# First pointwise layer of a convolution module in blocks of value columns with their gate columns; GpSimd's share of the taps spread over all tile pairs

### What does this kernel compute?

```python
CONV_K = 31
def conformer_conv(h, w_pw1, b_pw1, w_dw, b_dw, ln_g, ln_b, w_pw2, b_pw2):
    a = h @ w_pw1 + b_pw1                  # 1024 -> 2048
    val, gate = jnp.split(a, 2, axis=-1)
    x = val * jax.nn.sigmoid(gate)
    x = lax.conv_general_dilated(          # depthwise, causal, 31 taps
        x, w_dw[:, None, :].astype(x.dtype), window_strides=(1,),
        padding=[(CONV_K - 1, 0)], dimension_numbers=('NWC', 'WIO', 'NWC'),
        feature_group_count=C_WIDTH) + b_dw
    x = jax.nn.silu(layernorm(x, ln_g, ln_b))
    return x @ w_pw2 + b_pw2
```

### What does the change do?

The columns of the first pointwise layer are laid out anew: each of four blocks has 256 value columns and their 256 gate columns, and each block is turned and gated by itself, two tiles at a time, in the middle of the next block's products. GpSimd takes 4, 6, 6 and 6 taps of the four tile pairs; TensorE takes 8 instead of 10 for tiles 6 and 7. For tiles 0 and 1 VectorE starts without GpSimd's sum and adds it in after eight taps (`join`). GpSimd makes the lower parts of units 51 and 52 after its last tap. VectorE's remaining lower parts (units 49 and 50) and the gating of later tiles are put between taps.

```diff
@@ -58,11 +58,11 @@
 MAX_ITEMS = 12
 
 def pe_taps(c):
-    return 11 if c < 6 else 10
+    return (11, 11, 11, 8)[c // 2]
 
 
 def pool_taps(c):
-    return (0, 8, 5, 6)[c // 2]
+    return (4, 6, 6, 6)[c // 2]
 
 
 def first_diag(c):
@@ -71,14 +71,16 @@
 
 def pool_steps(c):
 
-    return sum(2 * pool_taps(b) for b in range(2, c, 2))
+    return sum(2 * pool_taps(b) for b in range(0, c, 2))
 
 
 def dve_steps(c):
 
-    return sum(CONV_K - pe_taps(b) - pool_taps(b) for b in range(c))
-
-
+    return sum(CONV_K - pe_taps(b) - pool_taps(b) for b in range(c)) + min(c, 2)
+
+
+POOL_JOINS = 8
+POOL_UNITS = range(U_PW2, U_PW2 + 2)
 DIAGS = 8
 WARM_HEAD = 8, 4
 WARM_NORM = 6, 16
@@ -224,7 +226,7 @@
         ffn_lo = [sem("ffn_lo0"), sem("ffn_lo1")]
         ffn_down0 = sem("ffn_down0")
         h_ffn = sem("h_ffn")
-        val_copied, gatec_copied, vg_turned = sem("val_copied"), sem("gatec_copied"), sem("vg_turned")
+        vg_copied, vg_turned = sem("vg_copied"), sem("vg_turned")
         sig_done, glu_done, conv_step = sem("sig_done"), sem("glu_done"), sem("conv_step")
         diag_set, diag_used, conv_merged = (sem(n) for n in ("diag_set", "diag_used", "conv_merged"))
         pool_step = sem("pool_step")
@@ -269,7 +271,11 @@
 
         def vg_bank(c):
 
-            return 5 if c == 4 else c % 4
+            return 2 + c % 2
+
+        def pw1_half(b):
+
+            return (gated, act_tmp)[b % 2]
 
         def wait(e, s, value):
 
@@ -350,7 +356,7 @@
                 step[0] += 1
                 return step[0]
 
-            for c0 in range(2, KT, 2):
+            for c0 in range(0, KT, 2):
                 pool.wait_ge(glu_done, c0 + 2)
                 for c in (c0, c0 + 1):
                     k = pe_taps(c0)
@@ -367,6 +373,11 @@
                     added, made = step[0], following
                     pool.wait_ge(pool_step, added)
             assert step[0] == pool_steps(KT)
+            for u in POOL_UNITS:
+                pool.wait_ge(hi_split, u + 1)
+                pool.wait_ge(lo_split, u)
+                pool.tensor_tensor(w_lo[:, ring_slot(u), :], raw_at(raw_slot[u]), w_hi[:, ring_slot(u), :].bitcast(F32),
+                                   ALU.subtract).then_inc(lo_split, 1)
             for b in [0] + list(range(EXPERTS, MAX_ITEMS - 1)):
                 pool.dma_start(y_rows[b * P:(b + 1) * P, :], y_out[:, :]).then_inc(zero_rows_in if b else y_rows_in, 16)
             for t in range(TT):
@@ -561,25 +572,22 @@
                     act.activation(diags[:, q % DIAGS, :], ident, ACT.Copy,
                                    scale=par[:, C_W_DW + c * CONV_K + k:C_W_DW + c * CONV_K + k + 1]).then_inc(diag_set, 1)
 
-            for j in range(2):
-                u0 = U_PW1 + 4 * j
-                act.wait_ge(w_used, u0 + 2)
-                wait(act, vg_turned, 4 * j)
+            for b in range(4):
+                act.wait_ge(w_used, U_PW1 + 2 * b + 2)
+                wait(act, vg_turned, 2 * (b - 1))
                 for t in range(TT):
-                    act.activation(gated[:, t, :], bank[4 + t][:, :], ACT.Copy, scale=rstd(t)).then_inc(val_copied, 1)
-                splits(u0 + 2 + RING)
-                if j == 1:
-                    diagonals(range(DIAGS))
-                act.wait_ge(w_used, u0 + 4)
-                for t in range(TT):
-                    act.activation(act_tmp[:, t, :], bank[6 + t][:, :], ACT.Copy, scale=rstd(t)).then_inc(gatec_copied, 1)
-                for c in range(4 * j, 4 * j + 4):
+                    act.activation(pw1_half(b)[:, t, :], bank[4 + 2 * (b % 2) + t][:, :], ACT.Copy, scale=rstd(t)).then_inc(vg_copied, 1)
+                if b < 3:
+                    splits(U_PW1 + 2 * b + 1 + RING)
+                for c in (2 * b, 2 * b + 1):
                     act.wait_ge(vg_turned, c + 1)
                     wait(act, glu_done, c - 3)
                     act.activation(sig[:, c % 4, :], bank[vg_bank(c)][:, SEQ:2 * SEQ], ACT.Sigmoid,
                                    bias=par[:, C_B_PW1 + 8 + c:C_B_PW1 + 9 + c]).then_inc(sig_done, 1)
-                if j == 0:
-                    splits(u0 + 4 + RING)
+                if b < 2:
+                    splits(U_PW1 + 2 * b + 2 + RING)
+                if b == 2:
+                    diagonals(range(DIAGS))
             diagonals(range(DIAGS, first_diag(KT)))
             act.dma_start(act_tmp[0:1, :, :].rearrange("p t s -> p (t s)"), b_pw2).then_inc(b_pw2_in, 16)
             splits(TRUNK_UNITS)
@@ -741,6 +749,8 @@
 
             def split_unit(u):
                 dve.wait_ge(hi_split, u + 1)
+                if u - 1 in POOL_UNITS:
+                    dve.wait_ge(lo_split, u)
                 s = ring_slot(u)
                 dve.tensor_tensor(w_lo[:, s, :], raw_at(raw_slot[u]), w_hi[:, s, :].bitcast(F32), ALU.subtract).then_inc(lo_split, 1)
 
@@ -898,15 +908,17 @@
             splits(U_PW1 + RING)
             taps = [0]
 
-            def conv(c0):
+            def conv(c0, between={}):
 
                 for k in range(pe_taps(c0) + pool_taps(c0), CONV_K):
-                    first = k == pe_taps(c0) + pool_taps(c0)
+                    n = k - pe_taps(c0) - pool_taps(c0)
+                    first = n == 0
+                    if n in between:
+                        between[n]()
                     for c in (c0, c0 + 1):
                         w = par[:, C_W_DW + c * CONV_K + k:C_W_DW + c * CONV_K + k + 1]
-                        if first and not pool_taps(c):
-                            ins = dve.tensor_scalar(conv_acc[c], xc[:, c, k:k + SEQ], w, par[:, C_B_DW + c:C_B_DW + c + 1],
-                                                    ALU.mult, ALU.add)
+                        if first and c0 == 0:
+                            ins = dve.tensor_scalar(conv_acc[c], xc[:, c, k:k + SEQ], w, None, ALU.mult)
                         else:
                             if first:
                                 dve.wait_ge(pool_step, pool_steps(c0 + 2))
@@ -917,6 +929,14 @@
                         ins.then_inc(conv_step, 1)
                         taps[0] += 1
 
+            def join():
+
+                dve.wait_ge(pool_step, pool_steps(2))
+                for c in range(2):
+                    dve.wait_ge(conv_step, taps[0] - 1)
+                    dve.tensor_tensor(conv_acc[c], conv_acc[c], yc[:, c, :], ALU.add).then_inc(conv_step, 1)
+                    taps[0] += 1
+
             def merge(tiles):
 
                 for c in tiles:
@@ -924,19 +944,25 @@
                     dve.wait_ge(conv_step, dve_steps((c // 2) * 2 + 2))
                     dve.tensor_tensor(yc[:, c, :], bank[4 + c % 4][:, 0:SEQ], yc[:, c, :], ALU.add).then_inc(conv_merged, 1)
 
-            splits(U_PW1 + 2 + RING)
-            for j in range(2):
-                for c in range(4 * j, 4 * j + 4):
+            def glu(tiles):
+
+                for c in tiles:
                     dve.wait_ge(sig_done, c + 1)
                     dve.scalar_tensor_tensor(out=xc[:, c, CONV_K - 1:CONV_K - 1 + SEQ], in0=bank[vg_bank(c)][:, 0:SEQ],
                                              scalar=par[:, C_B_PW1 + c:C_B_PW1 + c + 1], in1=sig[:, c % 4, :],
                                              op0=ALU.add, op1=ALU.mult).then_inc(glu_done, 1)
-                if j == 0:
-                    splits(U_PW1 + 4 + RING)
-                    dve.wait_ge(glu_done, 4)
-                    conv(0)
+
+            def second_block():
+                splits(U_PW1 + 2 + RING)
+                glu(range(2, 4))
+
+            glu(range(2))
+            dve.wait_ge(glu_done, 2)
+            conv(0, {4: second_block, POOL_JOINS: join, 13: lambda: glu(range(4, 6))})
+            dve.wait_ge(glu_done, 4)
+            conv(2, {10: lambda: glu(range(6, KT))})
             dve.wait_ge(glu_done, KT)
-            conv(2)
+            done[0] = POOL_UNITS[-1] + 1
             merge(range(2))
             conv(4)
             merge(range(2, 4))
@@ -1258,7 +1284,7 @@
                         last.then_inc(w_used, 1)
                 return last
 
-            def pair(units, dsts, nf=BLK, between=None, biased=False, first=None):
+            def pair(units, dsts, nf=BLK, between=None, biased=False, first=None, amid=None):
 
                 per = KT // len(units)
                 for q, u in enumerate(units):
@@ -1270,6 +1296,8 @@
                         continue
                     pe.wait_ge(lo_split, u + 1)
                     for t in range(TT):
+                        if q == 0 and t == 1 and amid:
+                            amid()
                         toks = slice(t * P, (t + 1) * P)
                         for k in range(per):
                             kt = q * per + k
@@ -1488,28 +1516,32 @@
             for k in range(0, KT, 4):
                 pe.wait_ge(h_ffn, 3 + k // 4)
                 turn_h(2, range(k, k + 4), [1])
-            for j in range(2):
-                u0 = U_PW1 + 4 * j
-                wait(pe, val_copied, 2 * j)
```

(43 more changed lines are left out.)

### What does the profiler show before the change?

One profiled execution on the slowest core, in us unless ns is written; L12 is line 12 of the kernel. 1 busy time (PEld: TensorE's weight loads), 2 busy tenths in 40 slices (PEclk: granted clock), 3 DMA queues, 4 the chain that ended last, 5 costly groups with the idle time before them and its releaser, 6 DMA issues.

```text
span 1377.6 us, 18020 instructions
## 1 busy us (share of the span) xinstructions
PE 1355.8 (98%) x6303; PEld 1127.1 (82%) x6303; DVE 1096.5 (80%) x934; ACT 915.3 (66%) x829; POOL 94.4 (7%) x73
## 2 busy tenths in 40 slices
PE   9999999999999999999999999999999999999997
PEld 7888888888788888888888888888888888888885
DVE  5655444479769889889888988988898898889886
ACT  6653334468556778677777867777786777768675
POOL 1000000048000000000000000000000000000400
PEclk9999999999999999999999999999999999999999
DMA  9535555350268999999999999999999999999993
GB/s 344 211 134 195 193 192 194 132 214 5 89 238 332 366 376 360 399 381 349 409 380 373 361 398 380 348 398 385 373 368 393 376 357 391 388 367 380 358 395 159
DMA packets 62241, 428.45 MB, mean 311 GB/s; under 512 B 7041, under 2 KB 7425, under 8 KB 12290
## 3 DMA queue, kind: packets, MB, share of 16 engines
q1 hardware_dynamic: 58320, 414.35, 77.0%
q0 software_dynamic: 3600, 13.11, 2.9%
q10 hardware_dynamic: 290, 0.57, 0.1%
HBM read 420.14 MB, written 7.86 MB: 311 GB/s over the span
## 4 chain that ended last, share of the span: by engine, by line
PE 90%; DVE 6%; ACT 2%; DMA 1%; issue 0%; ACTq 0%; SPq 0%; DVEq 0%
PE bank L1219 25%; PE bank L1221 25%; PE bank L1220 25%; DVE bank L915 3%; PE bank L1698 3%; PE bank L1654 2%; PE bank L1237 2%; PE bank L1624 1%; PE bank L1623 1%; PE bank L1627 1%; DMA raw<-trunk_dram 1%; DVE w_lo L745 1%; ACT w_hi L414 1%; PE bank L1684 0%; PE bank L1675 0%; PE bank L1530 0%
## 5 line engine op out<-in xcount | busy, mean ns | idle before, releaser
L1184 DVE TENSOR_TENSOR w_lo<-raw,w_hi 128x2048 fp32r<-128x2048 f32 x192 | 428.9, 2285 | 38.4 <-ACT w_hi L701 38.3
L1219 PE MATMUL bank<-w_hi,xT_hi 128*128 128x512 f32 (+1 forms) x1144 | 448.2, 392 | 0.0
L1221 PE MATMUL bank<-w_hi,xT_lo 128*128 128x512 f32 (+1 forms) x1144 | 442.5, 387 | 0.0
L1220 PE MATMUL bank<-w_lo,xT_hi 128*128 128x512 f32 (+1 forms) x1144 | 442.2, 387 | 0.0
L701 ACT ACTIVATE w_hi<-raw 128x2048 fp32r<-128x2048 f32 x192 | 351.3, 1911 | 12.6 <-DMA raw<-experts_dram 12.6
L751 DVE TENSOR_TENSOR w_lo<-raw,w_hi 128x2048 fp32r<-128x2048 f32 x144 | 321.9, 2283 | 15.8 <-ACT w_hi L420 15.8
L420 ACT ACTIVATE w_hi<-raw 128x2048 fp32r<-128x2048 f32 x144 | 267.0, 1942 | 10.7 <-DMA raw<-experts_dram 8.7
L1221 PEld LDWEIGHTS bank<-w_hi,xT_lo 128*128 128x128 f32 x1144 | 214.9, 188 | 44.1
L1220 PEld LDWEIGHTS bank<-w_lo,xT_hi 128*128 128x128 f32 x1144 | 215.2, 188 | 41.6
L1219 PEld LDWEIGHTS bank<-w_hi,xT_hi 128*128 128x128 f32 x1144 | 215.0, 188 | 41.3
L1219 PE MATMUL bank<-w_hi,hT_hi 128*128 128x512 f32 x468 | 182.1, 389 | 0.0
(11 more groups left out here) (265 smaller groups left out, 1076.1 us busy)
## 6 DMA issues: line engine op xcount, KB each, us to landing
raw<-experts_dram SPq DMA_DIRECT2D x336, 1024.0 KB, 7.2
raw<-trunk_dram SPq DMA_DIRECT2D x54, 1024.0 KB, 5.0
y_rows<-y_out POOLq DMA_DIRECT2D x11, 512.0 KB, 4.7
raw<-trunk_dram SPq DMA_DIRECT2D x2, 512.0 KB, 7.3
xn_rows<-xn POOLq DMA_DIRECT2D x2, 512.0 KB, 3.1
out_dram<-raw SPq DMA_DIRECT2D x4, 256.0 KB, 2.4
raw<-bands_dram SPq DMA_DIRECT2D x1, 768.0 KB, 8.7
h<-x_in_dram ACTq DMA_DIRECT2D x1, 512.0 KB, 4.9
```

The lines of the kernel that those rows point to most:

```text
L1184: dve.tensor_tensor(w_lo[:, s, :], raw_at(m % RING), w_hi[:, s, :].bitcast(F32), ALU.subtract).then_inc(lo_split, 1)
L1219: pe.matmul(dst, a_hi, b_hi, start=first, stop=False)
L1220: pe.matmul(dst, a_hi, b_lo, start=False, stop=False)
L1221: return pe.matmul(dst, a_lo, b_hi, start=False, stop=last)
```

### How long did it take before?

| | before |
|---|---|
| time, median of 3 runs | 1380.95 us |
| profiled execution, time / span | 1379.41 us / 1377.6 us |
| PE busy | 1355.8 us (98%) |
| DVE (VectorE) busy | 1096.5 us (80%) |
| ACT (ScalarE) busy | 915.3 us (66%) |
| POOL (GpSimd) busy | 94.4 us (7%) |
| 291 to 302 us: PE / DVE / ACT / POOL busy | 11.00 / 8.24 / 6.17 / 7.62 us |
| 302 to 315 us | 12.52 / 13.00 / 8.47 / 12.46 us |
| 315 to 355 us | 39.94 / 39.97 / 32.51 / 26.75 us |
| 355 to 375 us | 17.58 / 13.61 / 9.21 / 0.00 us |

### Did it help?

The edit cost 0.82% of the run time.

| | before | after |
|---|---|---|
| time, median of 4 runs | 1380.79 us | 1391.27 us (1389.23 to 1394.33) |
| ratio, 95% interval | | 1.0082 [1.0065, 1.0099] |
| profiled execution, time / span | 1379.41 / 1377.6 us | 1389.23 / 1387.6 us |
| POOL busy | 94.4 us | 101.6 us |
| mean granted clock of TensorE | 0.994 | 0.989 |

The change costs 10.5 us; the range ended at 1380.2 us. The two profiled executions differ by 9.8 us, and all of it arises between 338 and 378 us.

A forecast was written before the change was run, and what follows sets the result against it. VectorE was taken to bound the convolution stage: six and 4.6 us would be 10 us, mostly lost in waits on GpSimd's chain, leaving the stage about 3.6 us earlier. Predicted 1377.4 us, range 1374.8 to 1380.2.

The forecast's parts named there:

- VectorE's chain sets the stage, and starts six microseconds earlier: Around the depthwise convolution VectorE sets the time; with gate columns one block earlier it can start near 286.5 instead of 292.5 us.
- Most of that is lost in waits, as GpSimd becomes a second chain that ends at 338 us: In the convolution, most of 10 us (six from the earlier start, 4.6 from moved lower parts) goes; GpSimd's chain, from 287, gives 338.
- VectorE waits for the third block's sigmoids on the way: In the convolution, tiles 4 and 5 wait for these sigmoids near 307.5 us, so VectorE gets there no sooner than GpSimd.
- GpSimd and VectorE slow each other: While VectorE forms two lower parts (6.27 us, not 4.6), a GpSimd addition took 3.33 instead of 1.3; about 3.5 us added.
- The last 34 taps take 13.4 us from there: After GpSimd's 338 us, VectorE's last 34 taps and the merges end at 353; the stage ends about 3.6 us earlier.
- TensorE's 82 taps end at 352.4 us: In the convolution, 82 taps at 0.434 us are 35.6 us, begun about 1 us later than before (316.8), ending at 352.4.
- GpSimd's two lower parts take 5 us each and end near 348, in time: After GpSimd's taps, its two lower parts take 5 us each and end near 348, in time for the second pointwise layer.
- What follows only shifts: Behind the convolution stage, which ends about 3.6 us earlier, everything only moves in time.
- The strongest way to the other side: GpSimd slower: 2 us lost per pair, lower parts twice as long, convolution ending near 359, about 1383.5 us; slower overall 0.08.

### Why was the prediction wrong?

The main cause: GpSimd's two lower parts, instructions of 4.6 us each, start 0.04 us after VectorE's first tap of tiles 6 and 7. That tap and the next read both of their tensors from SBUF, and each lasts as long as a GpSimd instruction: 9.68 us for the two instead of 0.89. This hold of 8.8 us, less 2.7 us that the change won, put the last merge 6.1 us late, and the wait that it left TensorE in halved its clock and cost 4.1 us more: together 10.2 of the 10.5 us by which the kernel became slower. With nothing added but a wait that lets these two taps go first, the kernel took 1377.09 us instead of 1391.27, a ratio of 0.9978 [0.9964, 0.9992] to the kernel before. With GpSimd's two instructions cut into four pieces each and started at the same moment, the two taps took 3.05 us and the kernel 1378.72.

Point by point:

- **VectorE's chain sets the stage, and starts six microseconds earlier.** Right: its first gating product came 12.55 us after it had cleared the margin in front of the convolution's tokens, instead of 19.16.
- **Most of that is lost in waits, as GpSimd becomes a second chain that ends at 338 us; VectorE waits for the third block's sigmoids on the way.** Right: from 286.51 us on the chain that ended last ran through GpSimd, whose last addition ended at 338.66 us, and VectorE had waited 1.75 us for the sigmoids and 3.17 us for GpSimd.
- **GpSimd and VectorE slow each other: 3.5 us more for GpSimd while VectorE makes two lower parts.** Right in size. One addition took 3.34 us instead of 1.3 and one product 2.97 instead of 1.04, together about 4 us. GpSimd's whole chain took 52.2 us (286.51 to 338.66), where the forecast had 51.
- **The last 34 taps take 13.4 us from there, and the stage ends 3.6 us early, near 353.** This is the step that failed. The same mutual slowing was charged for the early pair alone; at the end of the taps it was priced at nothing, though GpSimd's longest instructions begin there just as VectorE comes to the one form of tap with two inputs in SBUF. They held it for 8.8 us, and the stage ended 6.1 us late. With GpSimd's two instructions put behind these taps by a wait, the stage from the clearing to the last merge took 80.5 us (274.40 to 354.91) against 83.2 before: 2.7 us early, close to the 3.6 forecast. The medians on that chip (1379.92 and 1377.09) lie 2.8 us apart; the interval of the ratio allows 1.1 to 5.0.
- **TensorE's 82 taps end at 352.4 us.** Right: they were through near 351.3, and did not limit the stage.
- **GpSimd's two lower parts take 5 us each and end near 348, in time.** Right (4.6 us each, 348.0), and no help: in time for the layer that needs them, but in the way of the taps.
- **What follows only shifts.** Wrong too. TensorE waited 8.27 us for the late merges, its granted clock was 0.50 from 356.5 to 376.5 us (before, from 360 to 366.5), and from the start of the last four merges on 4.1 us more were lost. With 7.3 us of products whose result is thrown away put into that wait, the kernel took 1385.88 us instead of 1391.27 (4.0 us less, when each is taken against the kernel before measured beside it), with the hold still there. The Trainium skill, in "TensorE: Matmul & The Clock Gate" (What's actually happening), says that a gate passes half the pulses of the 2.4 GHz clock to an idle TensorE; the trace agrees, with 1.89 us for eight products ahead of the wait and 3.78 behind it.
- **The strongest way to the other side was a slower GpSimd, at 1383.5 us.** The side was right and the mechanism was not: GpSimd's chain was 1.2 us longer than forecast, not 2 us for each pair, and its two lower parts took 4.6 us each and not twice the 5. Its instructions were too long for VectorE, not for its own chain. The sum of this case was loose as well: four pairs at 2 us from 353 give 361, not 359; three would give 359.

There was a sign in the trace before. VectorE's three pairs of taps with both inputs in SBUF took 1.91, 1.69 and 0.87 us there. Beside the first two pairs GpSimd ran instructions of 0.5 to 1.2 us; by the third its arithmetic was over (342.5 us, for taps at 343.43). So a hold was there to be read, but a short one, as GpSimd's instructions were short.

The Trainium skill, in "GPSIMD Engine Reference" (8. Key points), says that GpSimd shares its SBUF interfaces with VectorE and contends with VectorE instructions that have two SBUF inputs. The runs agree: the taps with one SBUF input ran at 0.39 us beside the same GpSimd work, while each of the two others lost the whole of a GpSimd instruction (4.85 and 4.92 us, against 4.58 and 4.62). No run changed where these two taps read from, so that it is the two SBUF inputs rests on this comparison.

Of the 0.9 us between the 2.7 won where GpSimd waits for the two taps and the 3.6 forecast, GpSimd's chain can carry all: it was 1.2 us longer than the forecast had it. No run tested that by itself.

### What carries over to other kernels?

Before work is given to GpSimd, look at which VectorE instructions run beside it: one with two inputs in SBUF can lose the length of a whole GpSimd instruction, so the long ones go behind them by a wait, or are cut up. Cut into quarters at the same moment, the same work cost 2.2 us on VectorE instead of 8.8. And a stall that leaves TensorE idle can cost more than its length: here 4.1 us came on top of the 6.1 us by which the merges were late.

### What did the runs show of the hardware that was not expected?

- The hold is by instruction. Two VectorE taps met two GpSimd subtractions and took one each, 4.85 and 4.92 us; when these were cut into four pieces, the two taps took 3.05 us together.
- It works both ways: with the work for the first two tiles, VectorE's two lower parts took 5.60 us instead of 4.49 where GpSimd computed nothing, and GpSimd's addition 3.34 us instead of 1.3.
- A product of 128 x 128 float32 with ones is two instructions in the trace: 64 of them, put into TensorE's wait, were 128 instructions and took 14.45 us at a granted clock of 1.00, 0.11 us an instruction.
- Products in the wait don't keep the clock up for good: with them it was 0.89 from 362 to 368 us and 0.65 from 368 to 376. It fell near 367 us, during eight products with one row of weights (4.65 us) that had begun at full clock. The kernel before shows the same without a long wait: there it fell near 360 us, during the same eight products (357.57 to 362.46), and was back near 366.5.
